# Sampled attention moved into the merge stage, uneven gate-product parts and a two-term low-rank tile, in one decoder step

### What is the reference?

```python
h = rmsnorm(x, norm_mix_pre)
z = h @ w_in
q_a, k_a, v_a, r_a, g_a, q_b, k_b, v_b, gate_a, gate_b = _split(z, IN_SPLITS)
log_a = jax.nn.log_sigmoid((r_a @ w_gate_up + b_gate).astype(jnp.float32)) / GLA_TAU   # r_a has 16 columns
o_a, S_new = gla_recurrence(q_a, k_a, v_a, log_a, S0)
o_a = rmsnorm(o_a, gla_norm) * jax.nn.silu(g_a)
o_b = sink_attention(q_b, k, v, rel, valid, sinks)          # window of 128 keys; sampled tokens use a cache
merged = jax.nn.sigmoid(gate_a) * (o_a @ w_branch_a) + jax.nn.sigmoid(gate_b) * (o_b @ w_branch_b)
x = x + rmsnorm(merged @ w_out, norm_mix_post)
x = x + rmsnorm(conv_ffn(rmsnorm(x, norm_ffn_pre), ...), norm_ffn_post)
```

### What was edited?

The low-rank columns move to the last of the 19 tiles and stand in it twice: rows 0 to 15 hold the high part of the weight, rows 16 to 31 its remainder, and the up-projection weight is repeated for both, so that tile takes two matmuls per group instead of three. The first two gate weight tiles are fetched within the last projection tile. At the attention border only two constants are loaded by SyncE ahead of z; six others are issued by ScalarE, and TensorE waits for the first two alone. The gate products of each window are given out as 10, 9, 7, 7 and 7 groups. The sampled tokens' inputs are loaded in the last window, and their attention is no longer a stage: its products stand between the first merge products (0 to 3), with ScalarE's and VectorE's parts ordered likewise. The merge has three gate buffers instead of two, multiplies the gates in place, and uses two pairs of PSUM banks for its first eight steps and four pairs from then on. The block with the sampled tokens (the fifth) is read back last, after their results are stored.

```diff
--- before.py
+++ after.py
...
-Z_QA, Z_KA, Z_VA, Z_GA, Z_R, Z_QB, Z_KB, Z_VB, Z_GATE_A, Z_GATE_B = 0, 2, 4, 8, 12, 13, 17, 18, 19, 27
+Z_QA, Z_KA, Z_VA, Z_GA, Z_QB, Z_KB, Z_VB, Z_R, Z_GATE_A, Z_GATE_B = 0, 2, 4, 8, 12, 16, 17, 18, 19, 27
...
+    def split_both(self, dve, n, pair, slot):
+        dve.wait_ge(self.hi_ready.sem, self.hi_ready.count(n + 1))
+        hi = self.hi[slot][:, :, RANK:2 * RANK]
+        self.nc.vector.tensor_tensor(hi, self.raw[slot][:, :, RANK:2 * RANK], hi.bitcast(F32), ALU.subtract).then_inc(self.lo_ready.sem, 1)
...
+                    if isinstance(n, int) and n == N_MIX - 1:
+                        sp.wait_ge(ws.lo_ready.sem, ws.lo_ready.count(N_MIX))
+                        for first in range(2):
+                            ws.prefetch(sp, dram["w_in"][N_MIX + first], first)
...
+                        if isinstance(n, int) and n == Z_R:
+                            for k in range(KD):
+                                nc.tensor.matmul(pg.bank[b][:, :TB], ws.hi[slot][:, k], h_hi[:, k, tokens(b)], start=k == 0, stop=False)
+                                last = nc.tensor.matmul(pg.bank[b][:, :TB], ws.hi[slot][:, k], h_lo[:, k, tokens(b)], start=False, stop=k == KD - 1)
+                            last.then_inc(psum_full.sem, 1)
+                        else:
+                            project_block(pg, ws, h_hi, h_lo, pg.bank[b], n, slot, b)
...
-        loads = [(ident, dram["ident"]), (w_up, dram["w_gate_up"].rearrange("r (t c) -> r t c", t=2)),
-                 (b_up, dram["b_gate"]), (g_norm, dram["gla_norm"]),
-                 (minus_sink, dram["sinks"]), (keep, dram["scan_keep"]), (causal, dram["causal"]), (rel, dram["rel_first"])]
+        first_loads = [(w_up, dram["w_gate_up"].rearrange("r (t c) -> r t c", t=2)), (ident, dram["ident"])]
+        loads = [(b_up, dram["b_gate"]), (keep, dram["scan_keep"]), (rel, dram["rel_first"]), (minus_sink, dram["sinks"]),
+                 (causal, dram["causal"]), (g_norm, dram["gla_norm"])]
         @block.sync
         def _(sp):
-            for tile, src in loads:
-                sp.dma_start(tile[:], src).then_inc(S["att_const_in"].sem, 16)
+            for tile, src in first_loads:
+                sp.dma_start(tile[:], src).then_inc(S["att_first_in"].sem, 16)
...
+                if not more:
+                    inputs.load(sp)
...
-            ws.load(sp, 0, 0, 0)
-            ws.load(sp, 1, 0, 1)
...
+            for tile, src in loads:
+                act.dma_start(tile[:], src).then_inc(S["att_const_in"].sem, 16)
...
+        PARTS = (0, 10, 19, 26, 33, 40)
...
+                for group in range(PARTS[part], PARTS[part + 1]):
+                    b, k = group // KD, group % KD
+                    if group == 0:
+                        pe.wait_ge(ws.hi_ready.sem, ws.hi_ready.count(i + 1))
+                        pe.wait_ge(ws.lo_ready.sem, ws.lo_ready.count(i + 1))
+                    if k == 0 and (due := S["psum_read"].count(i * NB + (b - 1))) is not None:
+                        pe.wait_ge(S["psum_read"].sem, due)
+                    last = pg.split_matmul(b_gemm[(slot + b) % 2][:, :TB], ws.hi[slot][:, k], ws.lo[slot][:, k],
+                                           h_hi[:, k, b * TB:(b + 1) * TB], h_lo[:, k, b * TB:(b + 1) * TB], k == 0, k == KD - 1)
+                    if k == KD - 1:
+                        last.then_inc(ws.psum_full.sem, 1)
...
-            pe.wait_ge(S["att_const_in"].sem, S["att_const_in"].count(16 * len(loads)))
-            pe.wait_ge(S["zeroed"].sem, S["zeroed"].count(9))
+            pe.wait_ge(S["att_first_in"].sem, S["att_first_in"].count(16 * len(first_loads)))
...
+    def load(self, sp):
+        for tile, src in self.loads():
+            sp.dma_start(tile, src).then_inc(self.pg["smp_in"].sem, 16)
...
+    EARLY = 6
+    GATES = 3
...
+            sp.dma_start(k_cache[:], dram["k_cacheT"]).then_inc(S["k_cache_in"].sem, 16)
+            sp.dma_start(bias[:], dram["sample_bias"]).then_inc(S["k_cache_in"].sem, 16)
+            load_o(0)
             for tile, src in late_loads:
                 sp.dma_start(tile, src).then_inc(S["smp_late_in"].sem, 16)
-            load_branches(pg, sp, o_raw, 0)
             sp.dma_start(rstd[:], dram["rstd1"]).then_inc(S["rstd1_in"].sem, 16)
-            load_branches(pg, sp, o_raw, 1)
-            out = [(dram["swa_k_sample"][:, 0:WIN - SLEN], dram["k_cache"][:, SLEN:]),
-                   (dram["swa_v_sample"][:, 0:WIN - SLEN], dram["v_cache"][:, SLEN:]),
-                   (dram["swa_k_promptT"], z[Z_KB, :, SEQ - WIN:SEQ]), (dram["swa_v_promptT"], z[Z_VB, :, SEQ - WIN:SEQ])]
-            for dst, src in out:
-                sp.dma_start(dst, src).then_inc(S["smp_out"].sem, 16)
+            load_gates(0)
+            load_o(1)
+            load_gates(1)
+            load_gates(2)
...
+            load_o(2)
+            for i, (n, b) in enumerate(STEPS):
+                if i >= 2:
+                    store(i - 2)
+                if i == 3:
+                    load_o(3)
+                if i == 5:
+                    sp.wait_ge(S["o_out_ready"].sem, S["o_out_ready"].count(1))
+                    sp.dma_start(o_all[0:4, :, SEQ:T].rearrange("t p c -> p t c"), o_out[:]).then_inc(S["smp_o_stored"].sem, 16)
+                    sp.wait_ge(S["o_win_ready"].sem, S["o_win_ready"].count(1))
+                    sp.dma_start(o_all[4:8, :, SEQ:T].rearrange("t p c -> p t c"), o_win[:].rearrange("p t s c -> p t (s c)")
+                                 ).then_inc(S["smp_o_stored"].sem, 16)
+                    sp.wait_ge(S["u_read"].sem, S["u_read"].count(4))
+                    for t in range(2):
+                        sp.dma_start(dram["gla_state_sample"][:, 2 * t:2 * t + 2].rearrange("s h d v -> (h d) s v"), state_out[:, t]
+                                     ).then_inc(S["smp_out"].sem, 16)
+                    sp.wait_ge(S["smp_o_stored"].sem, S["smp_o_stored"].count(32))
+                    load_o(4)
+                if i + GATES < len(STEPS):
+                    load_gates(i + GATES)
+                if b == 1 and n + 2 < NT:
+                    ws.load(sp, n + 2, n // 2 + 1, n % 2)
...
+                if b == 3:
+                    act.wait_ge(S["u_read"].sem, S["u_read"].count(4))
+                    act.wait_ge(S["o_out_ready"].sem, S["o_out_ready"].count(1))
+                if b == 4:
+                    act.wait_ge(S["smp_out"].sem, S["smp_out"].count(16 * 4))
...
+            decays()
+            ws.split_lo(dve, 1, 0, 1)
+            decayed()
+            maximum()
+            low(0)
+            scale(0)
+            masked()
+            normalise()
+            gated(0)
+            states(0)
+            low(1)
+            gated(1)
+            turned_probabilities()
+            states(1)
+            low(2)
+            gla_out()
+            gated(2)
+            states(2)
+            gated(3)
+            states(3)
+            for i, (n, b) in enumerate(STEPS):
+                if i > 3:
+                    gated(i)
+                if n == 0 and 2 <= b < NB - 1:
+                    low(b + 1)
+                if b == NB - 1 and n + 2 < NT:
+                    ws.split_lo(dve, n + 2, n // 2 + 1, n % 2)
...
+            logits_and_values()
+            scores()
+            within()
+            products(0)
+            outputs()
+            updates(0)
+            products(1)
+            turn_probabilities()
+            updates(1)
+            sum_squares()
+            products(2)
+            window_out()
+            updates(2)
+            products(3)
+            updates(3)
+            for i in range(4, len(STEPS)):
+                products(i)
...
-            mixer_phases(pg, ws)
-            with ExitStack() as branches:
-                o_raw = [branches.enter_context(nc.sbuf_tensor(f"o_raw{i}", [P, 8, TB], F32)) for i in range(2)]
-                rstd = branches.enter_context(nc.sbuf_tensor("rstd_sb", [P, T], F32))
-                sample_phase(pg, o_raw, rstd)
-                merge_phase(pg, ws, o_raw, rstd)
+            with ExitStack() as small:
+                sample_merge_phase(pg, ws, *mixer_phases(pg, ws, small))
...
-    w_up[:RANK] = a["w_gate_up"][0]
+    w_up[:RANK] = w_up[RANK:2 * RANK] = a["w_gate_up"][0]
...
```

More of the change, by code:

```diff
@@ L1100, in body @@
                 nc.tensor.transpose(b_w[:, 0:P], swa[:, 5], ident[:]).then_inc(S["vb_turned"].sem, 1)
+                if isinstance(i, int) and i == 0:
+                    pe.wait_ge(S["zeroed"].sem, S["zeroed"].count(9))
                 pe.wait_ge(S["k_win_ready"].sem, S["k_win_ready"].count(i + 1))
@@ L1186, in sample_phase @@
     L2 = 2 * NS
-    with ExitStack() as own, nc.Block() as block:
[L1188 to L1207, removed]
@@ L1226, in _, with bank, used_before, load_gates @@
+        def bank(i, branch):
+            return pg.bank[2 * bank_pair(i) + branch][:, :TB]
+        def used_before(i):
```

(204 more changed lines are left out.)

501 lines of the change are left out of this document (203 added, 298 removed).

### What does the profiler show before the change?

One profiled execution on the slowest core, in us unless ns is written; L12 is line 12 of the kernel. 1 busy time (PEld: TensorE's weight loads), 2 busy tenths in 40 slices (PEclk: granted clock), 3 DMA queues, 4 the chain that ended last, 5 costly groups with the idle time before them and its releaser, 6 DMA issues. The chain is left out here.

```text
span 2968.0 us, 45562 instructions
## 1 busy us (share of the span) xinstructions
PE 2817.2 (95%) x16342; PEld 2723.3 (92%) x16342; DVE 1688.1 (57%) x2688; ACT 1145.7 (39%) x2032; POOL 407.9 (14%) x570
## 2 busy tenths in 40 slices
PE   7999998999999968989969999999999979999997
PEld 7999997888888858989969999999999979999997
DVE  6111115666666646545567788778877754453443
ACT  6000003444444433234345455454555444343332
POOL 1555001111111102320000000000111110010101
PEclk9999998999999969999979999999999989999999
DMA  6777213333333255452435443544344436444342
GB/s 245 257 261 254 72 63 104 94 91 91 91 91 93 81 179 191 163 206 93 154 147 210 154 175 125 216 149 176 126 176 157 167 113 196 148 153 148 132 148 81
DMA packets 225842, 443.05 MB, mean 149 GB/s; under 512 B 23168, under 2 KB 179392, under 8 KB 211648
## 3 DMA queue, kind: packets, MB, share of 16 engines
q1 hardware_dynamic: 219408, 395.63, 39.0%
q0 software_dynamic: 6336, 46.14, 4.2%
HBM read 321.38 MB, written 121.48 MB: 149 GB/s over the span
## 5 line engine op out<-in xcount | busy, mean ns | idle before, releaser
L328 PE MATMUL bank<-x_hi_ffn,pair_hi_ffn 128*128 128x346 f32 (+1 forms) x1848 | 596.2, 323 | 9.6 <-DVE x_lo_ffn L315 5.1
L329 PE MATMUL bank<-x_hi_ffn,pair_lo_ffn 128*128 128x346 f32 (+1 forms) x1848 | 596.0, 322 | 0.0
L330 PE MATMUL bank<-x_lo_ffn,pair_hi_ffn 128*128 128x346 f32 (+1 forms) x1848 | 595.3, 322 | 0.0
L137 PE MATMUL bank<-h_hi_sb,w_hi_sb 128*128 128x416 f32 x1400 | 503.1, 359 | 17.3 <-DVE h_lo_sb L568 11.7
L139 PE MATMUL bank<-h_lo_sb,w_hi_sb 128*128 128x416 f32 x1400 | 493.3, 352 | 0.0
L138 PE MATMUL bank<-h_hi_sb,w_lo_sb 128*128 128x416 f32 x1400 | 492.2, 352 | 0.0
L257 ACT ACTIVATE pair_hi_ffn<-pair_raw 128x512 fp32r<-128x512 f32 x448 | 280.6, 627 | 272.7 <-PE bank L330 272.4
L328 PEld LDWEIGHTS bank<-x_hi_ffn,pair_hi_ffn 128*128 128x128 f32 x1848 | 350.8, 190 | 12.2 <-DVE x_lo_ffn L315 6.3
L261 DVE TENSOR_TENSOR pair_lo_ffn<-pair_raw,pair_hi_ffn 128x512 fp32r<-128x512 f32 x448 | 307.0, 689 | 81.0 <-ACT pair_hi_ffn L257 67.3
L329 PEld LDWEIGHTS bank<-x_hi_ffn,pair_lo_ffn 128*128 128x128 f32 x1848 | 349.6, 189 | 0.0
L330 PEld LDWEIGHTS bank<-x_lo_ffn,pair_hi_ffn 128*128 128x128 f32 x1848 | 349.4, 189 | 0.0
(11 more groups left out here) (284 smaller groups left out, 4242.5 us busy)
## 6 DMA issues: line engine op xcount, KB each, us to landing
pair_raw<-w_ffn_sums SPq DMA_DIRECT2D x64, 1024.0 KB, 6.7
pair_raw<-w_ffn_in SPq DMA_DIRECT2D x64, 768.0 KB, 4.5
z<-z_stage_sb SPq DMA_DIRECT2D x175, 208.0 KB, 1.9
w_raw_out<-w_ffn_out SPq DMA_DIRECT2D x60, 512.0 KB, 3.3
src_raw_out<-act SPq DMA_DIRECT2D x55, 416.0 KB, 4.3
x_pre<-w_ffn_in POOLq DMA_DIRECT2D x22, 1024.0 KB, 5.7
w_ffn_sums<-x_pre POOLq DMA_DIRECT2D x22, 1024.0 KB, 4.4
w_raw_sb<-w_in SPq DMA_DIRECT2D x35, 512.0 KB, 4.0
```

Of the source, the lines that this page charges most:

```text
L137: pe.matmul(out, w_hi, x_hi, start=first, stop=False)
L328: pe.matmul(out, w_hi, x_hi, start=k == 0 and q < 4, stop=False, skip_group_check=True)
L329: pe.matmul(out, w_lo, x_hi, start=False, stop=False, skip_group_check=True)
L330: last = pe.matmul(out, w_hi, x_lo, start=False, stop=k == 3, skip_group_check=True)
```

### How fast was the old version?

| | |
|---|---|
| median of three runs | 2971.69 us (2970.45 to 2974.2) |
| profiled execution, time | 2969.94 us |
| profiled execution, span | 2968.0 us |
| mean granted TensorE clock | 0.973 |
| TensorE matmul busy | 2817.2 us (95%) |
| VectorE busy | 1688.1 us (57%) |
| ScalarE busy | 1145.7 us (39%) |
| GpSimd busy | 407.9 us (14%) |

### What was predicted before the run?

The prediction took TensorE to bound the kernel around the change, with savings where that breaks down: 7.5 + 4 + 8 + 28 = 47.5 us, giving 2925 us, range 2908 to 2946.

### What happened to the run time?

Run time stayed within half a per cent, down by 0.31%.

The changed kernel takes 2962.31 us (median of nine runs, 2960.34 to 2968.47) against 2971.69 us; the ratio is 0.9969 with a 95% interval of 0.996 to 0.9978. It is faster by 9 us where 47 were forecast. In the profiled executions the spans are 2960.8 and 2968.0 us, so the traces have 7.2 us to explain.

A forecast was written before the change was run, and what follows sets the result against it.

The forecast's parts named there:

- The low-rank tile saves 7.5 us: Low-rank tile of the projection: one of three products dropped, 40 matmuls, 7.5 us saved on TensorE's path.
- the shorter queue at attention's border and the earlier weights save 4 us: Border into attention: TensorE's 10.0 us wait for z shrinks as six loads leave SyncE's queue; 4 us with earlier weights.
- The uneven parts save 8 us: Attention windows: two more groups ahead cover the 0.5 us wait before the first decay product, 8 us over 16 windows.
- The sample attention inside the merge saves 28 us: Attention's end into the merge, 1054 to 1140 us: 63 us of sample arithmetic, waits and half clock become 35.
- The strongest way to the other side: Merge: fixed-order sample instructions grow 35 us to over 85; smaller later gate parts add window waits; near 2980 us; slower: 0.04.

### Why was the prediction wrong?

The forecast was 2925 us, 47 us faster; the change gave 9. The main cause is a loop that the new merge made through SyncE's queue: it took 37 us back. In the new order, the loads of the gates of step i + 3 wait until step i is merged, and the store of step i - 1 stands behind them. With two output buffers GpSimd may do step i + 1 only when that store has landed. Add, gate loads, store and landing are 5.09 us a step and up to 7.7 us where a weight load stands ahead of the store, against 4.5 us of products. TensorE ran ahead as far as its four pairs of banks let it and then waited: 6.8 us inside the merge, in its last 60 us, and 32.8 us behind it while the other engines worked off the steps that it had finished (11.9 us before). Issuing each store as soon as its step is merged, ahead of the gate loads, took the changed kernel from 2962.31 to 2925.05 us; giving it a third output buffer instead took it to 2928.71 us.

Point by point:

- *The low-rank tile saves 7.5 us; the shorter queue at attention's border and the earlier weights save 4 us.* Both as forecast. The last matmul of the projection starts 7.5 us earlier (452.10 to 444.59). The wait for the first z tile fell from 10.0 to 7.6 us, and a wait of 1.9 us for the low part of the first gate weights, in the first window, is gone: 4.3 us together. Only 2.4 us of that is the queue's; with six loads off SyncE's list, most of the wait for z stayed.
- *The uneven parts save 8 us, the wait before the first decay product.* Right in mechanism, sized too low. The attention stage is 13.8 us shorter (591.4 to 577.7), of which the weights' wait is 1.9. Putting the even parts back made that stage 11.3 us and the kernel 10 us longer. The forecast left out the wait at the turned probabilities (2.6 us), which went as well, and the new waits of up to 0.2 us for ScalarE's copy of the gate products, 3.0 us over 16 windows, which its case for the other side had named.
- *The sample attention inside the merge saves 28 us, as 63 us of overhead become 35.* This is the step that failed. From attention's end to the next stage running it was 262.3 us before and 278.7 us after: 16.4 us longer and not 28 shorter. The forecast took the steady merge as bound by TensorE because it had been so before (60.00 us busy in 60), and priced only the start of the stage. It did not follow the new list of SyncE around once to see what each store now waits for. With the store issued first, this stretch is 241.9 us, so the rebuilt stage without the loop is worth 20.4 us; even then the forecast would have been 8 us too high. The 40 steps are 180 us of products at 4.5 us each, and 13 us are the wait behind them; what is left over was 69 us before (the forecast counted 63, as it stopped at 1140 us) and is 49 us with the store first, where it expected 35. Part of that are 8.6 us of waits for the branch blocks and a granted clock of 0.81 from 1030 to 1117.5 us.
- *The strongest way to the other side: short instructions in fixed order hold the merge back.* It named the right stage and the wrong mechanism for the loss there. The kernels with the store first and with three output buffers keep all of the sample instructions where the change put them, and have 36 to 33 us less in their spans than the changed kernel.

That the kernel with the store issued first has the forecast time, 2925 us, is partly luck: everything up to the end of attention gave 23.0 us in it where 19.5 were forecast, and the stretch of the merge 20.4 where 28 were; the spans of the profiled executions differ by 43.3 us.

### What carries over to other kernels?

When buffers are rotated and a queue's order is changed, write down for each buffer the whole loop (who frees it, which instruction must be issued before the freeing one, what that one waits for) and compare its length with the pace of the bounding engine; here 5.1 us against 4.5 us a step, and 7.7 with a weight load, was the main part of what took back 37 of 47 us, four fifths of the gain. A store that frees a buffer belongs ahead of loads that wait for the same event or a later one. The loop shows in the trace as an engine that is far from busy waiting the same 3.7 to 3.8 us in most steps, and only later, when the banks between are used up, as a wait of the bounding engine. The Trainium skill, "Perfetto Trace Analysis", section "Optimization Strategy", says that the same gap repeating on the engine that should be saturated can mean too few buffers; here a third buffer did remove it, but the even gap stood on GpSimd, while TensorE had only four gaps in the merge from it and one long one behind.

### What did the runs show of the hardware beyond what was expected?

- GpSimd's add of 128x416 took 1.73 to 1.74 us in the steady steps of the kernel before and of the one with the store issued first, where VectorE's multiply of the next gates (128x832) runs beside it. In the changed kernel, where the loop had shifted the add away from that, it took 1.06 to 1.40 us from 1133 us on. The traces show the two side by side, and no run isolates it. The kernel with the slower adds is the faster one, so the slower add cost nothing here.
- A store of 208 KB landed 1.9 us after its issue (median, 1140 to 1250 us) in the merge of the kernel before and of the one with the store first, 2.9 us behind the gate loads in the changed kernel, and 5.3 us in one step (1145.32 to 1150.61) behind a 512 KB weight load. In these traces, what was issued ahead is part of a store's price.
